# Expert weights of a mixture-of-experts step in 2 MB units with 16 KB per partition, in place of 1 MB units with 8 KB or 4 KB

### Which function is being tuned?

```python
# 288 tokens, D_MODEL = D_FF = 1024, 32 experts, each token goes to its top 4
def expert_block(args):
    xblk, e = args
    gu = xblk @ w_gu[e] + b_gu[e]            # w_gu[e]: 1024 x 2048, 8 MB
    gate, up = jnp.split(gu, 2, axis=-1)
    gate = jnp.minimum(gate, SWIGLU_LIMIT)
    up = jnp.clip(up, -SWIGLU_LIMIT, SWIGLU_LIMIT)
    hid = (up + 1.0) * (gate * jax.nn.sigmoid(gate * SWIGLU_ALPHA))
    return hid @ w_dn[e] + b_dn[e]           # w_dn[e]: 1024 x 1024, 4 MB
```

### What does the change do?

A unit is now 2 MB: the loads of gate/up are four per expert, with two neighbouring rows (2 x 8 KB) per partition, and those of down two per expert, with four neighbouring rows (4 x 4 KB) per partition. Places are pairs of the old ones: six in the ring and one of `misc` and `vmask` together are filled again and again; one of half of `wst` and one of `s0` with a part of `acc` are used once. That is 18 MB filled at the start as before, of which 14 MB are reused (before 15 MB, with `acc` among them). The first loads are issued in another order than they are used. The columns of `tok` are dealt out when ScalarE copies them, and the hidden values are read with a step of four by the transposes, so that they match the rows of a partition. `u_used` counts units of 2 MB. After the last gate/up and down the closing part is as before.

```diff
-    UNITS = KD + KF // 2
-    UCOLS = 2 * FF
+    GU_UNITS, DN_UNITS = KD // 2, 2
+    UNITS = GU_UNITS + DN_UNITS
+    ROWS_GU, ROWS_DN = D // P // GU_UNITS, FF // P // DN_UNITS
+    UCOLS = ROWS_GU * 2 * FF
+    UHALF = UCOLS // 2
...
         def unit_src(e, c):
-            if c < KD:
-                return io["w_gu"][0, e, c * P:(c + 1) * P, :]
-            c = 2 * (c - KD)
-            return io["w_dn"][0, e, c * P:(c + 2) * P, :].rearrange("(c p) n -> p c n", p=P)
+            if c < GU_UNITS:
+                n = ROWS_GU * P
+                return io["w_gu"][0, e, c * n:(c + 1) * n, :].rearrange("(p k) n -> p (k n)", k=ROWS_GU)
+            c, n = c - GU_UNITS, ROWS_DN * P
+            return io["w_dn"][0, e, c * n:(c + 1) * n, :].rearrange("(p k) n -> p (k n)", k=ROWS_DN)
...
-        FIRST = (6, 7, 9, 10, 11, 0, S_ONCE, H_ONCE, M_SLOT, 1, 2, 3, 4, 5, V_SLOT, Y_ONCE, 8, A_SLOT)
+        V_SLOT, H_ONCE, S_ONCE = range(UNITS, UNITS + 3)
+        places = [ring[:, c * UCOLS:(c + 1) * UCOLS] for c in range(UNITS)] + [late_pair[:], blk[:, 0:UCOLS]]
+        slots = [(v[:, 0:UHALF], v[:, UHALF:UCOLS]) for v in places]
+        slots.append((s0[:].rearrange("p i b v -> p (i b v)"), acc[:].rearrange("p c t -> p (c t)")[:, 0:UHALF]))
+        FIRST = (3, 4, 5, H_ONCE, 0, 1, 2, V_SLOT, S_ONCE)
+        LOADS = (3, 4, 5, 0, 1, 2, H_ONCE, V_SLOT, S_ONCE)
...
             for u in range(len(FIRST), U_ALL):
                 e, c = ORDER[u]
                 sp.wait_ge(u_used, before[u] + 1)
-                sp.dma_start(as_unit(weights(e, c), c), unit_src(e, c)).then_inc(place_loaded[slot_of[u]], 16)
+                sp.dma_start(places[slot_of[u]], unit_src(e, c)).then_inc(place_loaded[slot_of[u]], 16)
...
-                act.activation(tok[0:n, t, :], ps[0:n, XN_BANK[t]:XN_BANK[t] + 2, :].rearrange("p b n -> p (b n)"), ACT.Copy,
+                act.activation(tok[0:n, t, :].rearrange("n (j k p) -> n j k p", k=ROWS_GU, p=P),
+                               ps[0:n, XN_BANK[t]:XN_BANK[t] + 2, :].rearrange("p b n -> p (b n)")
+                               .rearrange("n (j p k) -> n j k p", k=ROWS_GU, p=P), ACT.Copy,
                                scale=rcol[0:n, t:t + 1]).then_inc(xn_copied, 1)
...
             def gate_up(e, c):
-                wait_weights(pe, e, c)
+                if c % ROWS_GU == 0:
+                    wait_weights(pe, e, c // ROWS_GU)
...
-                ins.then_inc(u_used, 1)
+                if c % ROWS_GU == ROWS_GU - 1:
+                    ins.then_inc(u_used, 1)
...
+                for c in range(DN_UNITS):
+                    wait_weights(pe, e, GU_UNITS + c)
+                    for k in range(ROWS_DN):
+                        x0 = k * P + c * SLOTS
+                        w, w0 = weights(e, GU_UNITS + c, k // 2), (k % 2) * D
                         ins = halves(5, hidT[:, x0:x0 + SLOTS], w[:, w0:w0 + BANK], w[:, w0 + BANK:w0 + D],
-                                     kc == 0, kc == KF - 1)
+                                     c == 0 and k == 0, c == DN_UNITS - 1 and k == ROWS_DN - 1)
                     ins.then_inc(u_used, 1)
...
-                for c in range(KF // 2):
-                    ins = pe.transpose(ps[:, 3, c * P:(c + 1) * P], ubuf[:, c * P:(c + 1) * P], ident[:])
+                for k in range(ROWS_DN):
+                    ins = pe.transpose(ps[:, 3, k * P:(k + 1) * P], hid_cols(k), ident[:])
```

More of the change, by code:

```diff
@@ L85, in build @@
     WSLOTS = 4
-    UNITS = KD + KF // 2
-    UCOLS = 2 * FF
-    assert 2 * FF == 2 * D
+    GU_UNITS, DN_UNITS = KD // 2, 2
[3 more added lines that the diff above has]
+    UHALF = UCOLS // 2
+    assert UCOLS == ROWS_DN * D and ROWS_GU == 2 and ROWS_DN == 4 and UHALF == 2 * FF
     with ExitStack() as ctx:
@@ L165, in build @@
         smp_tmp = acc[:, GH:KD, :].rearrange("p c t -> p (c t)")[:, 0:SB * P].rearrange("p (b v) -> p b v", b=SB)
-        misc = sb("misc", [P, UCOLS])
+        late_pair = sb("late_pair", [P, UCOLS])
+        misc = late_pair[:, 0:UHALF]
         misc_at = [0]
@@ L171, in front_only @@
             misc_at[0] += n
-            assert misc_at[0] <= UCOLS
+            assert misc_at[0] <= UHALF
             return v
@@ L180, in build @@
         fin = blk[:, 2 * T:(2 + KD) * T].rearrange("p (c t) -> p c t", t=T)
-        vmask = sb("vmask", [P, 2, SB, P])
+        assert 2 * SB * P == UHALF
+        vmask = late_pair[:, UHALF:UCOLS].rearrange("p (i b v) -> p i b v", i=2, b=SB)
         v_smp = tok[:, TT, 0:2 * P].rearrange("p (i v) -> p i v", i=2)
@@ L408, in unit_src @@
         def unit_src(e, c):
-            if c < KD:
-                return io["w_gu"][0, e, c * P:(c + 1) * P, :]
-            c = 2 * (c - KD)
-            return io["w_dn"][0, e, c * P:(c + 2) * P, :].rearrange("(c p) n -> p c n", p=P)
[L414 to L421, removed]
-        FIRST = (6, 7, 9, 10, 11, 0, S_ONCE, H_ONCE, M_SLOT, 1, 2, 3, 4, 5, V_SLOT, Y_ONCE, 8, A_SLOT)
-        assert FIRST.index(S_ONCE) < KD and FIRST.index(H_ONCE) < KD and FIRST.index(Y_ONCE) < 2 * KD
@@ L424, in build @@
-        w_out_late = [slots[i].rearrange("p (c n) -> p c n", c=KD) for i in (V_SLOT, 8)]
+            if c < GU_UNITS:
[5 more added lines that the diff above has]
+        places = [ring[:, c * UCOLS:(c + 1) * UCOLS] for c in range(UNITS)] + [late_pair[:], blk[:, 0:UCOLS]]
@@ new lines, in build @@
+        slots = [(v[:, 0:UHALF], v[:, UHALF:UCOLS]) for v in places]
+        slots.append((s0[:].rearrange("p i b v -> p (i b v)"), acc[:].rearrange("p c t -> p (c t)")[:, 0:UHALF]))
+        place_loaded = u_loaded[0:UNITS + 1] + [w_loaded[0], state_loaded[0]]
+        earlier_loads = {V_SLOT: 1, H_ONCE: NG + 1, S_ONCE: 1}
+        FIRST = (3, 4, 5, H_ONCE, 0, 1, 2, V_SLOT, S_ONCE)
+        LOADS = (3, 4, 5, 0, 1, 2, H_ONCE, V_SLOT, S_ONCE)
+        assert FIRST.index(H_ONCE) < GU_UNITS and FIRST.index(S_ONCE) <= 2 * GU_UNITS
@@ L425, in build @@
+        w_out_late = [late_pair[:, a:a + UHALF].rearrange("p (c n) -> p c n", c=KD) for a in (UHALF, 0)]
         PP0 = E - KD
-        ORDER = [(0, c) for c in range(KD)]
+        ORDER = [(0, c) for c in range(GU_UNITS)]
         for e in range(1, E + 1):
-            ORDER += [(e, c) for c in range(KD) if e < E]
-            ORDER += [(e - 1, c) for c in range(KD, UNITS)]
+            ORDER += [(e, c) for c in range(GU_UNITS) if e < E]
+            ORDER += [(e - 1, c) for c in range(GU_UNITS, UNITS)]
@@ L438, in build @@
             i, prev = queue.pop(0)
-            if i == A_SLOT and u >= (PP0 - 2) * UNITS:
-                i, prev = queue.pop(0)
             turn.append(slot_of.count(i) + 1 + earlier_loads.get(i, 0))
@@ L443, in build, with weights @@
             before.append(prev)
-            if i <= M_SLOT:
+            if i <= V_SLOT:
                 queue.append((i, u))
         last_use = {i: u for u, i in enumerate(slot_of)}
[L447 to L453, removed]
+        pg_slots = [slots[i][k] for i in sorted(range(UNITS), key=lambda i: last_use[i])[0:2] for k in range(2)]
+        pg_last = [last_use[i] for i in sorted(range(UNITS), key=lambda i: last_use[i])[0:2] for k in range(2)]
+        ple_turn = [NG + 2, NG + 1, NG + 1, NG + 1]
+        def weights(e, c, k):
+            return slots[slot_of[nth[e, c]]][k]
         def wait_weights(eng, e, c):
@@ L457, in wait_weights @@
             eng.wait_ge(place_loaded[slot_of[u]], 16 * turn[u])
[L459 to L463, removed]
+            if slot_of[u] == S_ONCE:
+                eng.wait_ge(state_loaded[1], 16 * 2)
         def most_rows(eng):
@@ L558, in load_first @@
                 (e, c), i = ORDER[u], slot_of[u]
-                sp.dma_start(as_unit(weights(e, c), c), unit_src(e, c)).then_inc(place_loaded[i], 16)
+                if i == S_ONCE:
+                    sp.dma_start(slots[i][0], unit_src(e, c)[:, 0:UHALF]).then_inc(state_loaded[0], 16)
+                    sp.dma_start(slots[i][1], unit_src(e, c)[:, UHALF:UCOLS]).then_inc(state_loaded[1], 16)
+                else:
+                    sp.dma_start(places[i], unit_src(e, c)).then_inc(place_loaded[i], 16)
             for u in range(PAIRS, KU):
@@ L563, in _ @@
             load_cols(NZ + 3)
-            for u in range(len(FIRST)):
-                i = slot_of[u]
-                if i == 6:
+            for i in LOADS:
+                if i == 3:
                     sp.wait_ge(s0_stored, 16 * KU)
-                if i == 9:
+                if i == 4:
                     sp.wait_ge(o_done, HEADS)
@@ L571, in _ @@
                     sp.dma_start(w_out_late[1], io["w_out"][0, :, 6 * P:8 * P].rearrange("(c p) n -> p c n", p=P)) \
-                        .then_inc(u_loaded[8], 16)
+                        .then_inc(u_loaded[V_SLOT + 1], 16)
                 if i == 0:
@@ L575, in _ @@
                 if i == H_ONCE:
-                    sp.wait_ge(h_done, 2)
-                if i == Y_ONCE:
                     sp.wait_ge(h_done, 4)
                 if i == V_SLOT:
```

(52 more changed lines are left out.)

### What does the profiler show before the change?

How to read it: one execution, slowest core, us unless ns; L and a number is a source line. 1 busy time by engine, 2 the same in 40 slices (tenths; PEclk the granted TensorE clock), 3 DMA queues, 4 the chain that set the end, 5 groups by cost and what they waited for, 6 DMA issues and landing times.

```text
span 1213.0 us, 12830 instructions
## 1 busy us (share of the span) xinstructions
PE 1154.0 (95%) x5514; PEld 555.7 (46%) x5515; DVE 278.2 (23%) x510; ACT 183.7 (15%) x316; POOL 22.8 (2%) x46
## 2 busy tenths in 40 slices
PE   9999999999999999999999989999999999989896
PEld 7777776534444444433333333333333343333365
DVE  3166832311211121112111211121112111111144
ACT  3151142211101010111111101001100111101032
POOL 4002000000000000000000000000000000000000
PEclk9999999999999999999999999999999999999998
DMA  8463589889999999999999999999999999999941
GB/s 228 131 168 92 151 268 422 327 352 417 418 416 417 417 418 418 416 418 417 416 418 417 418 416 417 417 417 418 417 417 418 417 417 417 417 418 417 413 164 41
DMA packets 125827, 437.71 MB, mean 361 GB/s; under 512 B 9756, under 2 KB 58024, under 8 KB 93000
## 3 DMA queue, kind: packets, MB, share of 16 engines
q1 hardware_dynamic: 122144, 434.02, 90.3%
q10 hardware_dynamic: 3304, 2.55, 0.7%
q0 software_dynamic: 320, 0.28, 0.1%
HBM read 432.08 MB, written 4.72 MB: 360 GB/s over the span
## 4 chain that ended last, share of the span: by engine, by line
PE 55%; DMA 38%; DVE 4%; ACT 2%; issue 1%; POOL 0%; ACTq 0%; DVEq 0%; POOLq 0%
PE ps L943 52%; DMA ring<-in_w_dn 38%; PE ps L1396 1%; PE ps L1414 1%; ACT wst L850 0%; DVE ring L1600 0%; DVE ring L1646 0%; DVE ring L1626 0%; DVE acc L1545 0%; DVE ring L1630 0%; POOL ring L689 0%; DVE ring L1634 0%; PE ps L960 0%; DVE tok L1548 0%; DVE ring L1685 0%
## 5 line engine op out<-in xcount | busy, mean ns | idle before, releaser
L943 PE MATMUL ps<-ring,wst 128*64 128x512 f32 x864 | 203.6, 599 | 30.8 <-DMA ring<-in_w_dn 30.0
L943 PE MATMUL ps<-ring,s 128*64 128x512 f32 x832 | 186.1, 594 | 2.7 <-DMA ring<-in_w_gu 2.7
L943 PE MATMUL ps<-ring,aT 128*64 128x512 f32 x800 | 178.2, 594 | 0.6 <-DMA ring<-in_w_gu 0.6
L943 PEld LDWEIGHTS ps<-ring,wst 128*64 128x64 f32 x864 | 57.4, 136 | 170.1 <-issue 106.2
L1846 DVE TENSOR_SCALAR wst<-ps 128x512 f32<-128x512 f32 x32 | 22.1, 692 | 484.5 <-PE ps L943 484.5
L943 PEld LDWEIGHTS ps<-ring,s 128*64 128x64 f32 x832 | 57.9, 137 | 126.6 <-issue 115.3
L943 PEld LDWEIGHTS ps<-ring,aT 128*64 128x64 f32 x800 | 56.0, 137 | 116.1 <-issue 110.9
L943 PE MATMUL ps<-aT,wst 128*128 128x288 f32 x384 | 95.1, 407 | 0.0
L943 PE MATMUL ps<-sel,tok 128*128 128x256 f32 (+1 forms) x432 | 93.5, 358 | 0.0
L862 ACT ACTIVATE wst<-wst 128x512 f32<-128x512 f32 x32 | 20.2, 632 | 483.5 <-DVE wst L1846 483.5
L1826 DVE TENSOR_TENSOR hT<-hT,ps 128x576 f32<-128x576 f32 x30 | 22.6, 755 | 273.7 <-PE ps L943 273.7
(11 more groups left out here) (275 smaller groups left out, 807.5 us busy)
## 6 DMA issues: line engine op xcount, KB each, us to landing
ring<-in_w_gu SPq DMA_DIRECT2D x204, 1024.0 KB, 20.9
ring<-in_w_dn SPq DMA_DIRECT2D x108, 1024.0 KB, 24.1
misc<-in_w_gu SPq DMA_DIRECT2D x19, 1024.0 KB, 21.1
vmask<-in_w_gu SPq DMA_DIRECT2D x18, 1024.0 KB, 21.5
wst<-in_w_in SPq DMA_DIRECT2D x28, 512.0 KB, 3.9
acc<-in_w_gu SPq DMA_DIRECT2D x12, 1024.0 KB, 20.9
vmask<-in_w_dn SPq DMA_DIRECT2D x8, 1024.0 KB, 24.3
misc<-in_w_dn SPq DMA_DIRECT2D x7, 1024.0 KB, 25.3
```

Of the source, the lines that this page charges most:

```text
L943: return pe.matmul(o, lhsT, rhs, start=start, stop=stop, skip_group_check=True)
```

### What were the times without the change?

| what | value |
|---|---|
| median of 3 runs | 1214.79 us (1213.73 to 1216.23) |
| span of the profiled execution, which is its own time | 1213.0 us |
| TensorE matmul busy | 1154.0 us (95%) |
| TensorE weight load busy (overlaps) | 555.7 us (46%) |
| VectorE, ScalarE, GpSimd busy | 278.2, 183.7, 22.8 us |
| granted TensorE clock, all windows up to 1150 us | 1.00 |
| moved by DMA | 437.71 MB, mean 361 GB/s |
| moved from 280 to 1100 us | 416 to 418 GB/s in each stretch |
| loads of 1 MB of gate/up, of down (ring), issue to landing | 20.9 us, 24.1 us |
| chain that ended last | PE 55%, DMA 38%, DVE 4%, ACT 2% |

### What did the forecast say?

The prediction took the stream of expert weights to set the pace. About 6 us gained by longer runs against 6.5 us lost to coarser places came to near nothing: no change, 1214.5 us, range 1203 to 1222 us.

### Faster or slower?

New time over old: 0.9872, so faster.

The changed kernel takes 1199.01 us (median, 1198.72 to 1201.29) where the kernel before takes 1214.85 us on the same chip: a ratio of 0.9872, 95% interval 0.986 to 0.9885.

The account below looks back on a forecast made before the run.

Parts of the forecast that it names:

- the stream of expert weights is what bounds the kernel: From about 490 us TensorE waits for down units, 30.0 us in all, while DMA engines are full at 414 to 419 GB/s.
- The gain from longer runs: In the expert weight stream, 16 KB runs give 420 rather than 417.3 GB/s, about 6 us less.
- The way to faster that the prediction named: In the weight stream, runs cost more than shown; 2% faster stream, 1202 us; chance 0.40 of faster by over 0.2%.
- The costs of coarser places: At the first refills, in reuse of places and at the end, 2 MB places cost 6.5 us together.
- the later refill: Early, with the DMA engines short of places, the first refill waits for 2 MB to be used: about 2 us later.
- the one reused MB fewer: While the places are all full, one MB fewer is reused, costing 2.5 us of stream.
- The last awaited down unit leaves sixteen matmuls where it left eight: At the kernel's end, sixteen matmuls instead of eight follow the last down unit's landing, adding 2 us.
- That strided reads hide: Strided reads of the transposes and the token copy are few and hide in TensorE's waits in the limited stretch; no cost.

### Why was the prediction wrong?

The main cause of the result: each packet of a weight load costs its DMA engine some 8 to 9 ns beside its bytes, and with runs of 16 KB the experts' weights take 24704 packets instead of 65536. The stream of weights sets the pace, and it went from 417 to 427 GB/s. With the runs alone put back, loads of 2 MB and all places kept, the stream was at 417 GB/s again and the kernel took 1220.0 us: the length of the runs is worth 21 us, and its 40832 packets fewer, spread over 16 engines, make that 8.2 ns for each.

- **That the stream of expert weights is what bounds the kernel** was right. TensorE waited 30.0 us for down units in the ring before and 23.0 us after, and the change of rate shows in the time in full. The DMA engines stay full in both.
- **The gain from longer runs, put at 6 us by a cost of 2.6 ns per run, is the step that failed.** The mechanism was right, the term was mis-sized: it was 20 to 21 us, and a run costs 8 to 9 ns. The 2.6 ns came from windows of 16 us in which 8 KB runs were taken to land (418.5 GB/s) and windows of 8 us in which 4 KB runs were (415). They stood some 5 us too late, so each held packets of the other size. The same windows of the same trace moved 5 us earlier give 421.1 and 409.5 GB/s over thirteen pairs, and a kernel with 8 KB runs only, measured by itself, streams at 421. The same sum from 421.1 and 409.5 gives 8.8 ns a run, 427 GB/s for 16 KB, 22 us less and, with the 6.5 us of costs against it, 1199 us. The prediction called its evidence thin, three GB/s between stretches that scatter by two; the trace held more than was read from it, as a difference of 12 GB/s was taken for 3.5. What makes the 5 us between the moving of the packets and the windows chosen is not shown.
- **The way to faster that the prediction named**, that a run costs more than the stretches show, is what happened, and its price of 1202 us was close to the measured 1199.0. The 2% of rate in it was not worked out from a cost of a run (measured: 2.4%), so that closeness is in part luck.
- **The costs of coarser places, put at 6.5 us, were nearly right.** With the old runs in loads of 2 MB the kernel was 5.6 us slower than before (3.5 to 7.7). Of its parts, the later refill and the one reused MB fewer were put at 4.5 us and came to some 3 us: from 200 to 280 us the changed kernel moved 338 GB/s instead of 360, and 339 with the old runs in the same places. The last awaited down unit leaves sixteen matmuls where it left eight, and the rest of the kernel behind its landing is 67.0 us instead of 65.0: the 2 us that were put for it.
- **That strided reads hide** was right where it was said. In the part where TensorE sets the pace two turns of an expert took 54.35 us instead of 54.17 (383.20 less 328.85, against 382.88 less 328.71), 0.09 us each, so there they show; afterwards TensorE waits for the stream either way.

So the sum had a gain of 6 against a loss of 6.5, and forecast no change at 1214.5 us; measured, it was a gain of 21 against a loss of 5 to 6.

### What carries over to other kernels?

Where a stream of weights sets the pace, count its packets: the weight layout that gives each partition its bytes in one run, in HBM and in SBUF both, takes off a fixed time per packet even at 4 and 8 KB, and a matmul doesn't mind which rows of the contraction a partition holds if the other operand's are dealt to match. Its price is coarser places, and it can be measured apart, by the same large loads with the old runs. To size such a cost, use a kernel in which all loads have one size: two such rates give the cost per packet and the price of every mixture. Where there is only one trace with both sizes in turn, move the windows to and fro before you read them: here 5 us made the difference between 2.6 and 8.8 ns.

### What did the runs show of the hardware?

- **A packet costs some 8 to 9 ns at sizes where its bytes take 151 ns or more.** The line through two measured streams (8 and 4 KB mixed, 8 KB alone) has 8.4 ns a packet and 151.4 ns per 4 KB. It gives the rates of three others, with gate/up alone or down alone in runs of 16 KB or with a 16 KB run written in two pieces, as 421.2, 423.1 and 422.0 GB/s where 421, 423 and 422 were measured, and 427 for 16 KB throughout, as measured. The trace of the kernel before alone gives 8.8 ns (409.5 GB/s for 4 KB, 421.1 for 8 KB), the time saved per packet 8.2 ns.
- **A packet is as long as the run that both sides have in one.** A 16 KB run in HBM written to two pieces of 8 KB in SBUF made 20864 packets more, one for each partition of each such load, and the stream fell from 427 to 422 GB/s.
- **For runs without end the line's slope**, 605.6 ns per 16 KB and engine, gives an estimate of 433 GB/s. The Trainium skill, page "DMA: Bandwidth & Descriptors", section "Where 436 GB/s comes from", puts the ceiling of the 16 SBUF ports at 435.2 GB/s; the line agrees within 1%.
- The same page of the Trainium skill, section "Why small descriptors are slow (HBM only)", names two costs, a fixed overhead of about 3 cycles per packet, which would be an estimated 3.5 ns at that page's 850 MHz, and 32 bytes of metadata for each DMA operation, an estimated cycle more. The measured 8 to 9 ns are well above both together, and the measurement decides.
- **The number of loads didn't matter** between 1 and 2 MB: with the same runs the stream moved 417 GB/s with both, although the 191 loads more bring 3056 small packets (9756 under 512 B against 6700).
- **Loads that write only 64 partitions ran at half the rate.** With each load of 2 MB cut into partitions 0 to 63 and 64 to 127 the stream moved 214 GB/s from 280 to 500 us, with the DMA engines busy all the time; a load of 1 MB took 55.9 us to land, and the kernel took 1999 us. The Trainium skill, page "SBUF — State Buffer", section "Door 1: The DMA port swizzle (why `[64,N]` ≈ `[32,N]`)", has partitions 0 to 63 on eight of the sixteen ports and the others on the other eight; half of 427 GB/s is in line with that. Loads to the two halves stood in turn in the queue and did not make up for it: 217 GB/s on average from 280 to 1100 us. From 1100 to 1800 us it was 242, more than half, and no run shows why.
- **In that run TensorE's granted clock fell too.** It was 1.00, the level of 2.4 GHz, from 410 to 415 us; the engine then stood idle from 415 to 420, and from 420 to 425 the clock was 0.50, the level of 1.2 GHz. The mean from 400 to 500 us was 0.80, with the engine busy for 64.6 of the 100 us; in the changed kernel it was busy all of those 100 us at 1.00.
